# First weight column of a two-block model split before the rest of x, and gated-attention values and gates as one 512-column panel

### What is the reference?

```python
def even_mixer(x, w_in, ...):                       # layer 0, the first work of the kernel
    conv_val, conv_gate, z, xbc, dt = jnp.split(x @ w_in, ...)
    u = conv_val * jax.nn.sigmoid(conv_gate)
    u = causal_depthwise_conv(u, conv_w, conv_b)     # 31 taps
    ...

def odd_mixer(x, w_in, w_gate2, b_gate, head_norm_g, w_out):   # layer 1
    q, k, v, g_out, g_low = jnp.split(x @ w_in, ...) # q, k 512 wide; v, g_out 1024 wide
    log_g = jax.nn.log_sigmoid(g_low @ w_gate2 + b_gate) / GLA_TAU
    o = gla_chunked(q, k, v, log_g)                  # 4 heads, 256 values each, chunks of 64 tokens
    o = rms_norm(o, head_norm_g) * jax.nn.silu(g_out)
    return o @ w_out
```

### What was edited?

At the start: the first weight piece is split by ScalarE and VectorE right behind the first token block of x. The first chunk of the first panel is computed in two halves, tokens 0 to 255 and then 256 to 511, and each half waits only for its own blocks of x. The second chunk follows as before. The 1 MB load of `mem` is issued behind the split of the second panel. The transposes of the parameters, and the work that needs them (parameter columns, the shift taps of the convolution, the first taps), move behind the second panel, and their input gets a place of its own.

In the gated attention: a head's values and gates (256 columns each) are loaded side by side into two row panels of 512 columns, four pieces of 256 rows each. One matmul covers values and gates of a token block (512 columns), one PSUM bank holds one token block, and the token blocks go in two pairs. ScalarE copies values and gates out separately for each token block and applies Silu to all four blocks of gates in one pass; the splits of the next heads' pieces move accordingly.

```diff
@@ -96,8 +96,8 @@
     add("xv1a", "xa_w_v1", 0, [0, PANEL], TM_MEM)
     add("gla_qk", "odd_w_in", 0, range(0, D, PANEL), FM)
     for hd in range(GH):
-        add("gla_v", "odd_w_in", 0, [D + GV * hd], TM)
-        add("gla_g", "odd_w_in", 0, [2 * D + GV * hd], TM)
+        add("gla_vg", "odd_w_in", 0, [D + GV * hd], RMA)
+        add("gla_vg", "odd_w_in", 512, [D + GV * hd], RMB)
     rows("odd_out", "odd_w_out", 0)
     add("xv1b", "xa_w_v1", 0, [2 * PANEL, 3 * PANEL], TM_MEM)
     attention(1)
...
@@ -661,6 +661,12 @@
                     for half in range(2):
                         src = w[name][0:D, half * D + col:half * D + col + P].rearrange("(k p) n -> p k n", p=P)
                         sp.dma_start(raw[:, s, :, half * P:half * P + P], src).then_inc(raw_loaded[s], 16)
+                    return
+                if stage == "gla_vg":
+                    dst = raw_row(n).rearrange("p (k n) -> p k n", n=512)
+                    for i in range(2):
+                        src = w[name][row:row + 512, col + i * D:col + i * D + GV].rearrange("(k p) n -> p k n", p=P)
+                        sp.dma_start(dst[:, :, i * GV:(i + 1) * GV], src).then_inc(raw_loaded[s], 16)
                     return
                 if kind in (RMA, RMB) or kind in PRODUCTS:
                     src = w[name][row:row + 512, col:col + 512].rearrange("(k p) n -> p k n", p=P)
...
@@ -1052,19 +1058,34 @@
                         ins = turn(dst[:, k * P:(k + 1) * P], h[:, t, (4 * i + k) * P:(4 * i + k + 1) * P])
                     ins.then_inc(aux_done, 1)
 
-            def x_turned(k):
-
-                if k % 4 == 0:
-                    for t in range(TT):
-                        aux_read(pe, "x", t, k // 4)
-
-            gemm("conv_in", x_hi, x_lo, panels=1, ready=x_turned)
+            def first_panel():
+
+                w_ready(1)
+                dst = next_chunk()
+                for half in range(2):
+                    tok = slice(half * PANEL, half * PANEL + PANEL)
+                    for k in range(KC):
+                        if k % 4 == 0:
+                            for t in (2 * half, 2 * half + 1):
+                                aux_read(pe, "x", t, k // 4)
+                        ins = product3(dst[:, tok], w_hi[:, 0, k, :], w_lo[:, 0, k, :], x_hi[:, k, tok],
+                                       x_lo[:, k, tok], k == 0, k == KC - 1)
+                ins.then_inc(chunk_done, 1)
+                w_ready(2)
+                dst = next_chunk()
+                for k in range(KC):
+                    ins = product3(dst[:, :], w_hi[:, 1, k, :], w_lo[:, 1, k, :], x_hi[:, k, :], x_lo[:, k, :],
+                                   k == 0, k == KC - 1)
+                ins.then_inc(chunk_done, 1)
+                at["panel"] = 1
+
+            first_panel()
+            gemm("conv_in", x_hi, x_lo, panels=1)
             pe.wait_ge(S["par_loaded"], 16 * len(PARAMS))
             for g in range(4):
                 turn(next_aux("par", g)[:, 0:PAR_ROWS[g]], par_in[0:PAR_ROWS[g], g, :]).then_inc(aux_done, 1)
             pe.wait_ge(S["shift_weights"], 16 * 16)
             turn(next_aux("shift")[:, 0:64], SHIFT_ROWS).then_inc(aux_done, 1)
-            gemm("conv_in", x_hi, x_lo, panels=1)
 
             def small_rows(key, n, heads):
...
@@ -1367,21 +1388,25 @@
                         ins = turn(dst[:, t * P:(t + 1) * P], GY[:, t, j * P:(j + 1) * P])
                     ins.then_inc(aux_done, 1)
 
+            vg_rows = [None] * TT
+
             def value_gate_products(hd, upto):
 
+                n = FIRST_PANEL["gla_vg"] + 2 * hd
                 while hd < GH and at["gate"] < upto:
-                    i, step_ = at["gate"] // 16, at["gate"] % 16
-                    t, k = step_ // KC, step_ % KC
-                    n = FIRST_PANEL["gla_v"] + 2 * hd + i // 2
-                    tok = slice((2 * (i % 2) + t) * P, (2 * (i % 2) + t + 1) * P)
-                    if step_ == 0:
-                        w_ready(2 * n + 2)
-                        at["dst"] = next_chunk()
-                    a = 2 * n % W_SLOTS
-                    ins = product3(at["dst"][:, t * GV:(t + 1) * GV], x_hi[:, k, tok], x_lo[:, k, tok],
-                                   w_hi[:, a:a + 2, k, :], w_lo[:, a:a + 2, k, :], k == 0, k == KC - 1)
-                    if step_ == 15:
+                    pair, j, t2, kk = at["gate"] // 16, at["gate"] // 4 % 4, at["gate"] // 2 % 2, at["gate"] % 2
+                    t, k = 2 * pair + t2, 2 * j + kk
+                    if at["gate"] % 4 == 0:
+                        w_ready(2 * n + j + 1)
+                    if k == 0:
+                        vg_rows[t] = next_chunk()
+                    tok, cols = slice(t * P, (t + 1) * P), slice(512 * kk, 512 * kk + 512)
+                    ins = product3(vg_rows[t][:, :], x_hi[:, k, tok], x_lo[:, k, tok], piece(w_hi, 2 * n + j)[:, cols],
+                                   piece(w_lo, 2 * n + j)[:, cols], k == 0, k == KC - 1)
+                    if k == KC - 1:
                         ins.then_inc(chunk_done, 1)
+                    elif t == TT - 1 and kk == 1:
+                        ins.then_inc(pieces_used, 1)
                     at["gate"] += 1
 
             odd_rows = [None] * TT
...
@@ -1413,8 +1438,7 @@
                   .then_inc(aux_done, 1)
                 if t == 0:
                     aux_read(pe, "kend", hd)
-
-                    chunk_read(pe, stage_chunk("gla_v") + 4 * hd + 1)
+                chunk_read(pe, stage_chunk("gla_vg") + 4 * hd + t)
                 for half in range(2 if t + 1 < TT else 1):
                     a, b = 64 * half, 64 * half + 64
                     pe.matmul(next_aux("gkv", hd, t, half)[:, 0:GV], GKT[e][a:b, t, :], GVV[a:b, e, t, :],
...
@@ -1436,8 +1460,8 @@
             aux_read(pe, "glow")
             pe.wait_ge(S["rows_loaded"], 80)
             gate(0)
-            gemm("gla_v", x_hi, x_lo, panels=1)
-            gemm("gla_g", x_hi, x_lo, panels=1)
+            value_gate_products(0, 32)
+            at["panel"] += 2
             keys_to_end(0)
             for hd in range(GH):
                 at["gate"] = 0
@@ -1449,7 +1473,7 @@
                     if last:
                         odd_products(4 * t + 3)
                     else:
-                        value_gate_products(hd + 1, 16 * t + 10)
+                        value_gate_products(hd + 1, 8 * t + 5)
                     if t:
                         tile_output(hd, t - 1)
                     elif hd:
...
@@ -1900,18 +1924,24 @@
             for t in range(TT):
                 act.dma_start(h[:, t, :], x_rows[:, t, :]).then_inc(x_loaded[t], 16)
             for t in range(TT):
+                if t == 1:
+                    split_chunk()
                 for i in range(2):
-                    if t == TT - 1 and i == 0:
-                        split_chunk()
                     bank = wait_aux(act, ("x", t, i))
                     act.activation(x_hi[:, 4 * i:4 * i + 4, t * P:(t + 1) * P],
                                    bank[:, :].rearrange("p (k n) -> p k n", n=P), ACT.Copy).then_inc(x_hi_done, 1)
+            split_to(1)
             act.dma_start(mem_in, w["mem"].rearrange("(t p) n -> p t n", p=P)).then_inc(S["mem_loaded"], 16)
-            split_to(1)
-            for g in range(4):
-                bank = wait_aux(act, ("par", g))
-                r = sum(PAR_ROWS[:g])
-                free_aux(act.activation(par[:, r:r + PAR_ROWS[g]], bank[:, 0:PAR_ROWS[g]], ACT.Copy), ("par", g))
+
+            def parameter_columns():
+
+                for g in range(4):
+                    bank = wait_aux(act, ("par", g))
+                    r = sum(PAR_ROWS[:g])
+                    free_aux(act.activation(par[:, r:r + PAR_ROWS[g]], bank[:, 0:PAR_ROWS[g]], ACT.Copy), ("par", g))
+                bank = wait_aux(act, ("shift",))
+                free_aux(act.activation(SHIFT_COLS, bank[:, 0:64], ACT.Copy), ("shift",))
+                aux_read(act, "par", 3)
 
 
             def conv_first(f):
...
@@ -1922,12 +1952,8 @@
                 act.activation(CV[:, f % 4, :], U[:, f, 0:T], ACT.Identity, scale=par_col("even_conv_w", f),
                                bias=par_col("even_conv_b", f)).then_inc(S["conv_first"], 1)
 
-            aux_read(act, "par", 3)
             act.wait_ge(consts_ready, 1)
             for f in range(KC):
-                if f == 0:
-                    bank = wait_aux(act, ("shift",))
-                    free_aux(act.activation(SHIFT_COLS, bank[:, 0:64], ACT.Copy), ("shift",))
                 split_to(FIRST_PANEL["conv_in"] + f + 2)
                 c = stage_chunk("conv_in") + 2 * f + 1
                 bank = wait_chunk(act, c)
@@ -1936,9 +1962,11 @@
                     chunk_read(act, stage_chunk("conv_in") + 2 * (f - 2))
                 free_chunk(act.activation(SG[:, f % 2, :], bank[:, :], ACT.Sigmoid), c)
                 if f == 1:
+                    parameter_columns()
```

(80 more changed lines are left out.)

### What did one profiled run look like?

One profiled execution on the slowest core, in us unless ns is written; L12 is line 12 of the kernel. 1 busy time (PEld: TensorE's weight loads), 2 busy tenths in 40 slices (PEclk: granted clock), 3 DMA queues, 4 the chain that ended last, 5 costly groups with the idle time before them and its releaser, 6 DMA issues.

```text
span 2232.6 us, 28015 instructions
## 1 busy us (share of the span) xinstructions
PE 2191.7 (98%) x11085; PEld 1815.8 (81%) x11085; DVE 1398.9 (63%) x2068; ACT 1035.7 (46%) x1826; POOL 131.4 (6%) x142
## 2 busy tenths in 40 slices
PE   8999999999999999999999999999999999999998
PEld 6886888888888888888888788888877787888777
DVE  5999877675756565735477575656553834641664
ACT  3253765353646542345435354553353534523453
POOL 1020000130000000400013000000000000000000
PEclk9999999999999999999999999999999999999999
DMA  6352235423676553321151446754233132132113
GB/s 176 103 153 86 76 100 181 163 67 132 187 219 156 158 158 99 120 76 57 57 194 62 151 102 203 189 132 118 90 132 95 38 95 78 56 95 94 57 40 122
DMA packets 188360, 260.54 MB, mean 117 GB/s; under 512 B 18083, under 2 KB 140710, under 8 KB 184006
## 3 DMA queue, kind: packets, MB, share of 16 engines
q1 hardware_dynamic: 172854, 198.52, 27.9%
q0 software_dynamic: 5712, 37.90, 7.3%
q10 hardware_dynamic: 9664, 22.33, 2.7%
HBM read 222.17 MB, written 9.18 MB: 104 GB/s over the span
## 4 chain that ended last, share of the span: by engine, by line
PE 88%; DVE 6%; ACT 4%; issue 1%; DMA 1%; ACTq 0%; DVEq 0%
PE gemm L852 25%; PE gemm L854 25%; PE gemm L853 25%; PE aux L983 3%; PE aux L854 2%; PE aux L853 2%; PE aux L852 2%; DVE w_lo L2673 1%; PE aux L1671 1%; ACT w_hi L1741 1%; PE gemm L1159 1%; DVE x_lo L2696 1%; DVE work L2811 1%; PE aux L1657 1%; PE aux L1626 1%
## 5 line engine op out<-in xcount | busy, mean ns | idle before, releaser
L852 PE MATMUL gemm<-x_hi,w_hi 128*128 128x512 f32 x1296 | 517.3, 399 | 5.2 <-DVE x_lo L2696 5.1
L853 PE MATMUL gemm<-x_lo,w_hi 128*128 128x512 f32 x1296 | 506.8, 391 | 0.0
L854 PE MATMUL gemm<-x_hi,w_lo 128*128 128x512 f32 x1296 | 506.7, 391 | 0.0
L2673 DVE TENSOR_TENSOR w_lo<-raw,w_hi 128x1024 fp32r<-128x1024 f32 x222 | 278.6, 1273 | 267.6 <-ACT w_hi L1741 266.6
L1741 ACT ACTIVATE w_hi<-raw 128x1024 fp32r<-128x1024 f32 x222 | 229.1, 1053 | 219.1 <-PE gemm L854 172.2
L852 PEld LDWEIGHTS gemm<-x_hi,w_hi 128*128 128x128 f32 x1296 | 244.6, 189 | 74.0 <-issue 17.1
L854 PEld LDWEIGHTS gemm<-x_hi,w_lo 128*128 128x128 f32 x1296 | 244.5, 189 | 51.9
L853 PEld LDWEIGHTS gemm<-x_lo,w_hi 128*128 128x128 f32 x1296 | 244.9, 189 | 47.4
L2669 DVE TENSOR_TENSOR w_lo<-raw,w_hi 128x1024 fp32r<-128x1024 f32 x140 | 169.2, 1221 | 171.4 <-ACT w_hi L1739 162.3
L852 PE MATMUL gemm<-w_hi,y_hi 128*128 128x512 f32 (+1 forms) x640 | 245.3, 383 | 1.1 <-DVE h L2760 1.1
L853 PE MATMUL gemm<-w_lo,y_hi 128*128 128x512 f32 (+1 forms) x640 | 242.2, 378 | 0.0
(11 more groups left out here) (418 smaller groups left out, 3312.5 us busy)
## 6 DMA issues: line engine op xcount, KB each, us to landing
raw<-in_mlp_w_dram SPq DMA_DIRECT2D x52, 1024.0 KB, 5.7
raw<-in_w_in_dram SPq DMA_DIRECT2D x31, 1024.0 KB, 5.3
work<-in_mlp_w_dram SPq DMA_DIRECT2D x18, 1024.0 KB, 11.9
work<-work POOLq DMA_DIRECT2D x12, 1024.0 KB, 7.0
raw<-in_odd_w_in_dram SPq DMA_DIRECT2D x12, 1024.0 KB, 5.3
raw<-in_even_w_in_dram SPq DMA_DIRECT2D x10, 1024.0 KB, 5.2
raw<-in_even_w_in_dram SPq DMA_DIRECT2D x16, 512.0 KB, 5.3
raw<-in_xa_w_k_dram SPq DMA_DIRECT2D x8, 1024.0 KB, 5.2
```

What stands on the lines that cost most here:

```text
L852: pe.matmul(dst, a_hi, b_hi, start=first, stop=False)
L853: pe.matmul(dst, a_hi, b_lo, start=False, stop=False)
L854: return pe.matmul(dst, a_lo, b_hi, start=False, stop=last)
L2673: dve.tensor_tensor(w_lo[:, s % W_SLOTS, :, :], raw_panel(s // 2)[:, :, half], w_hi[:, s % W_SLOTS, :, :].bitcast(F32), ALU.subtract)\
```

### How long did it take before?

| | |
|---|---|
| median of 3 runs | 2232.47 us (2231.71 to 2234.24) |
| profiled execution, span | 2232.6 us |
| TensorE matmul busy | 2191.7 us (98%) |
| VectorE busy | 1398.9 us (63%) |
| ScalarE busy | 1035.7 us (46%) |
| mean granted TensorE clock | 0.996 of full speed |
| chain that ended last | 88% TensorE, 6% VectorE, 4% ScalarE |

### What did the forecast say?

TensorE was taken to set the time in gated attention, VectorE and ScalarE being about half busy. From 2232.5 us, 4.3 (4.9 for matmul pairs less 0.6 for waits) and 2.4 for the start gave 2225.8 us, between 2222.5 and 2230.5.

### What happened to the run time?

Change in run time: +0.46%.

The changed kernel takes 2243.84 us (median of 4 runs, 2239.73 to 2244.62) against 2233.35 us before. The ratio is 1.0046, with a 95% interval of 1.0032 to 1.0060: it is slower, by about 10 us. The profiled execution has a span of 2241.4 us, 8.8 us more than the one of before.

What follows compares the result with a forecast made beforehand.

Steps and rivals of the forecast that it cites:

- 768 matmuls of 256 columns become 384 of 512, about 4.9 us: Gated attention, value and gate products: two halves cost 0.240 us, one whole 0.2272, so 384 pairs give about 4.9 us.
- ScalarE has two evacuations per token block and one more pass, but it has idle time for them: Gated attention: ScalarE, about half busy, was to absorb the extra copies and gate pass in idle time; no cost counted.
- I take off 0.6 us for waits on weight pieces that are now needed earlier: Gated attention: weight pieces needed earlier within a head cause waits, taken as 0.6 us off the gain.
- The strongest other side: Gated attention: TensorE waits 2 us for pieces in three heads, start gains nothing: 2233.6 us; slower was given 0.06.
- The start gives 2.4 us, the gain should be kept: Kernel start: less idle time before the first matmul and perhaps no slow clock, 2.4 us, between 0.5 and 3.9, kept.
- The step that moving the parameter transposes only shifts work: Kernel start: moving the parameter transposes shifts work without removing it, so the start's gain of 2.4 us should be kept.

### Why was the prediction wrong?

The main cause: the change makes the third weight piece of the next panels at the end of each head (the border of two heads). There VectorE can only begin its part, the remainder `w_lo`, after ScalarE has loaded a table, done the Silu pass and written the rounded part `w_hi`. VectorE stands for 5.2 us at the first border. The step that frees the PSUM bank of the gates and the gating of the last tile, which TensorE's transposes need, stand behind it. TensorE idled 3.64, 3.64 and 5.09 us at the three borders, 12.4 us, and then ran at the 1.2 GHz level for a while. From the transpose behind each gap to the next attention product it needed 4.55, 4.45 and 3.69 us; the same instructions took 2.93, 2.93 and 2.25 us in a run of the same panels with another order at the border and no wait. That is another 4.6 us.

The sum fits the traces. From the first attention product to the last output the changed kernel took 138.2 us and the run without these waits 120.8: 17.4 us lost, of which 17.0 are the idle time and the slow clock. Against them stand 3.4 us gained at the start, 1.3 in head 0 and 4.0 in the other heads, so TensorE is 8.7 us behind at the last output, and the two spans differ by 8.8. The kernel before with that split alone moved took 2242.49 us, 9.7 more than without it; the changed kernel with VectorE's part taken away from the end of the head took 2233.72 us, which gives the 10 us back.

Point by point:

- **"768 matmuls of 256 columns become 384 of 512, about 4.9 us".** Right. With the Silu pass moved behind the next head's operand and VectorE's split into the next head, heads 1 to 3 took 4.0 us less than before and head 0 1.2 us less; the whole kernel took 2226.19 us against 2233.94. The gain per pair is what a matmul takes beyond its columns: 0.120 us against 256 columns at 2.4 GHz, 0.107. "TensorE: Matmul & The Clock Gate" in the Trainium skill, section "Back-to-back issue gap", gives a fixed part of 2.5 ns for isolated matmuls, by which 384 fewer would save 1 us, an estimate from that figure; here it is 13 ns, and the measurement decides.
- **"ScalarE has two evacuations per token block and one more pass, but it has idle time for them".** This is the step that failed. The shares (VectorE and ScalarE half busy) say how much room there is in 30 us, and nothing of where an in-order engine has it. The extra copies, the Silu pass over four blocks and the split were put in one row at a place where TensorE ran out of other work 4.9 us after VectorE began to wait (1017.4 to 1022.3 us). Work put into time that was counted as free cost 12.4 us of waits, and 17.0 us with the slow clock behind them.
- **"I take off 0.6 us for waits on weight pieces that are now needed earlier".** The piece was the right suspect with the wrong victim. TensorE did not wait for the piece in the changed kernel; VectorE did, and TensorE waited for the work behind it. The waits were 12.4 us and not 0.6, and the slow clock behind them was not counted at all.
- **The strongest other side, 2 us of waits for weight pieces in each of three heads and no gain at the start, 2233.6 us.** It had the three heads but half the waits and not what was waited for, and it took the price of an idle gap as its length alone.
- **"The start gives 2.4 us, the gain should be kept".** The first matmul came 3.5 us earlier (12.01 instead of 15.50 us) and the slow clock of the first panel vanished, which put the second half of the first panel 4.7 us ahead (17.84 instead of 22.58 us); of that, 3.4 us were left at the first gate product in the changed kernel's trace. The step that moving the parameter transposes only shifts work was wrong: they now wait for ScalarE, which stands in the split of the fourth panel, 1.5 us in the changed kernel and 2.3 us in the run of the start alone. That run kept 1 us (2231.78 against 2232.83 us). With the parameters copied before that split the start alone took 2227.32 us against 2233.94.

### What carries over to other kernels?

On an in-order engine a new instruction can cost as much as the instructions behind it are late, so read at each place where one is inserted what it waits for, what stands behind it, and how long the bounding engine has other work: here VectorE stood for 5.2 us and had 3.2 us of work behind that, and TensorE had other work for 4.9 us. A busy share of one half is no slack by itself. Where the bounding engine idles for some microseconds, look for a stretch at half clock behind the gap: here it made the 12.4 us 17.

### What did the hardware show that was not expected?

- Gaps of 3.6 to 5.1 us on TensorE were followed by matmuls at the 1.2 GHz level for about 1.5 us of extra time each. The wait of 1.5 us for the parameters had no such tail (matmuls 0.25 us apart at once), and the one of 2.33 us had (0.43 us). The length of the gap does not settle it alone: two gaps of 2.41 us, in the kernel before with only the split moved, had none (granted clock 1.00).
- A table load of ScalarE took 1.28 us and the Silu began 0.01 us behind it. "ScalarE: Activation LUTs" in the Trainium skill, section "What ACT_TABLE_LOAD costs", gives the same load and about 1.38 us of drain besides; these rows show no such drain, since the copy before ended at 1019.21 and the load began at 1019.23.
